# The sample tile's two halves side by side on the array: a hybrid decoder step on one Trainium2 core

## The chip, the cores and the metric

One core of a Trainium2 chip. The metric is the device time of one execution in microseconds, as the median of several runs. A core has five engines that run beside each other and meet at semaphores: TensorE (PE in the rows; its weight loads stand apart as PEld), VectorE (DVE), ScalarE (ACT), GpSimd (POOL) and SyncE (SP), which issues most of the DMA transfers.

## What is computed

One inference step of a decoder with two layers, for a prompt of 256 tokens and for 8 samples of 8 new tokens each. All 320 tokens share the weights, which are f32:

```python
# layer 0
a_val, a_gate, z, xbc, dt = split(norm(x) @ w_in)
ya = silu(layer_norm(causal_conv(a_val * sigmoid(a_gate))))
y = ssd_scan(xs, dt, a, b, c, h0) + d_skip * xs      # samples start from an old state h0
x = x + concat([ya, rms_norm(y * silu(z))]) @ w_out   # first output projection, 1536 x 1024
x = x + swiglu(norm(x))                               # 2816 inner columns
# layer 1
q, k, v, qi, ki, wi, din, bg, cg = split(norm(x) @ w_in1)
att = attention over the keys that an indexer chooses (64 of the prompt, 256 of a sample's pages)
x = x + concat([att, bg * conv(cg * din)]) @ w_out1   # second output projection, 1024 x 1024
x = x + top-2-of-8 mixture of experts(norm(x))
```

The new states of the samples (8 x 512 KB) and the other buffers are outputs too.

## The kernel before

**Tiles.** The 320 tokens are three tiles (`TILES`, line 39): 128 and 128 prompt tokens and 64 sample tokens. In a product whose result has the tokens on the partitions, a tile of tokens is the stationary operand of TensorE (one column of the array for each token) and up to 512 weight columns stream past it. For tile 2 this uses 64 of the array's 128 columns. Results accumulate in PSUM, which has 8 banks of 128 partitions x 512 words (`bank`, line 254). Each engine has its own program, written out by hand, and the programs meet at counted semaphores, so the order of the work is that of the text.

**Layer 0, old states.** After the scan, each of the 8 samples contributes its old state: `turn_old(b)` transposes it, ScalarE copies the two halves out of PSUM (`old_state`, line 1058), and `from_old(b)` (line 1583) multiplies the padded C of the samples (64 stationary columns) with each of the two head groups, into rows 0 to 63 of banks 3 and 4 (`CARRIED`, line 595). `h_oldT` is one buffer, so the copies of sample b wait for the matmuls of b - 1. VectorE's `gated(2)` reads both banks.

**Layer 0, output projection.** `mix_out(h, i, blocks)` (line 1664) multiplies tile i by column half h of the weights (12 blocks of 128 rows) into a bank of its own (`MIX`, line 596). The order before: half 0 of tiles 0, 1, 2, then half 1 of tiles 0, 1, 2, its first 8 blocks and then its last 4. Tile 2 has to wait for its results to be turned (`turn_results(2)`). Between groups of four blocks stand the updates of the 8 states, `carry(b)` on TensorE (line 1653) and on VectorE (line 2449: a mask of the sample, then eight operations on the state); `CARRY` (line 598) lists after which group each stands. GpSimd stores a state when it is done (line 868). VectorE adds a finished half to x in `add_mixed` (line 2460). Weight pieces 7 and 8 are half 0, pieces 9 and 10 half 1; SyncE loads piece 9 when the old states are done (line 700).

**Behind it.** Norm, then ScalarE splits hT (line 1106), which waits for the norm and for all stored states. The feed-forward streams its weights in 11 steps through three slots of SBUF (`ff_step`, line 705; step j in slot j % 3), of which the first wait for the projection (lines 738 to 741) and the others for the step before in the same slot. Then the pieces of layer 1's input weights are loaded over the same slots (line 747).

**Layer 1.** `token_major` (line 1758) makes the token pieces: piece 0 (324 columns: indexer queries and key), piece 5 (256: keys and values) and, after the indexer's products, piece 1 (512: queries). ScalarE copies each tile out of its bank (lines 1146, 1154, 1185). When the indexer's products are done (`dots_mm`), SyncE starts to load the 128 pages of cached keys (line 753). The indexer's sum (line 1831) and its products (line 1820) are the places where the kernel already writes to several groups of PSUM rows in turns.

**Layer 1, output projection.** `out_part(i, h, b, parts)` (line 1948) has two parts, of the short convolution (1) and of the attention (0). For tile 2 part 1 is made early: half 0 into bank 4, then, after VectorE's maximum of the first pair of samples (`nmx_ready`, since bank 7 holds its scores), half 1 into bank 7. Part 0 of tile 2 is made last, into banks 4 and 5, behind the last attention. VectorE adds each half to x (`add_out`, line 2739). The mixture of experts follows; its weights stream through a ring of seven buffers.

Of the kernel before, what the change touches and what calls it, by code (L numbers as in the profile page):

```python
# [32 lines left out]
KD = D // P  # L33
# [152 lines left out]
def step_program(nc, inp, out):  # L186
    with ExitStack() as ctx:
# [196 lines left out]

        def slot(s):

            o = RING + s * STEP
            return at(o, KD, FS), at(o + KD * FS, KD, FS), at(o + 2 * KD * FS, 2, D)

        def to_split(kind, m):  # L390

            g, u, dn = slot(m // 2 % NSLOT0)
# [144 lines left out]
        LANDED = [("weights0", 48 * 4), ("weights1", 48 * 4), ("weights2", 48 * 3)] + \  # L537
# [127 lines left out]
        def _(sp):  # L665
# [39 lines left out]
            def ff_step(names, e, j):  # L705

                s_ = j % (NSLOT0 if e is None else NSLOT)
                g, u, dn = slot(s_)
                if e is not None:


                    j = (j - 3) % NSTEP
# [34 lines left out]
            for (p, c0, nc_), (signal, last) in zip(pieces1, (("ff_used", 9), ("ff_used", 9), ("ff_used", 10), ("ff_used", 11),  # L747
# [188 lines left out]
        def _(act):  # L936
# [171 lines left out]
            def split_hi(kind, m):  # L1108
                if kind == "gu":
                    if m % 2 == 0:  # L1110
                        act.wait_ge(sem(f"weights{m // 2 % NSLOT0}"), 48 * (m // 2 // NSLOT0 + 1))
# [42 lines left out]
            for i, t0, n in TILES:  # L1154
                act.wait_ge(sem("tok_mm"), i + 4)
                copy(tok[0:n, i, 512:768], bank(KV[i])[0:n, 0:256], "tok_ready")
# [28 lines left out]
            for i, t0, n in TILES:  # L1185
                act.wait_ge(sem("tok_mm"), i + 7)
                copy(tok[0:n, i, 0:512], bank(i)[0:n, :], "tok_ready")
# [189 lines left out]
        def _(pe):  # L1377
# [286 lines left out]
            def mix_out(h, i, blocks):  # L1664

                t0, n = TILES[i][1:]
                for at_, k in enumerate(blocks):
                    q = k // 8
                    ins = mm(bank(MIX[h, i])[0:n, :], mixT[:, k, t0:t0 + n], piece(7 + 2 * h + q)[:, k % 8, :],
                             q == 0 and at_ == 0, k == 11)  # L1670
                    if at_ % 4 == 3 and (h, i, k // 4 * 4 if h else at_ // 4 * 4) in CARRY:
                        carry(CARRY.index((h, i, k // 4 * 4 if h else at_ // 4 * 4)))
                return ins

            y_first = [4, 5, 6, 7, 0, 1, 2, 3, 8, 9, 10, 11]
            for i in range(3):
                if i == 0:
                    arrived(7)
                    arrived(8)
                    pe.wait_ge(sem("h_oldT_ready"), 2 * NB)  # L1680
                    pe.wait_ge(sem("mixT_ready"), 2)
                    pe.wait_ge(sem("ya_ready"), CA)
                elif i == 1:
                    pe.wait_ge(sem("mixT_ready"), 4)
                else:
                    turn_results(2)
                    pe.wait_ge(sem("mixT_ready"), 6)
                mix_out(0, i, y_first).then_inc(sem("mix_out_mm"), 1)
            arrived(9)
            for i in range(3):  # L1690
                ins = mix_out(1, i, range(8))
            ins.then_inc(sem("mix_out_mm"), 1)
            arrived(10)
            for i in range(3):
                mix_out(1, i, range(8, 12)).then_inc(sem("mix_out_mm"), 1)
# [260 lines left out]

            def mask(q):
# [95 lines left out]
            for h in range(2):  # L2053
                out_part(2, h, 4 + h, (0,))
# [138 lines left out]
        def _(dve):  # L2193
# [150 lines left out]
            def gated(i):  # L2344
# [3 lines left out]
                if i:  # L2348
# [5 lines left out]
                    for g in range(2):  # L2354
                        own.mark(dve.tensor_tensor(y[i][0:n, 8 * g:8 * g + 8, :], bank((AROW if i == 1 else CARRIED)[g], 8, HP)[0:n],
# [104 lines left out]
            def add_mixed(h, i):  # L2460

                n = TILES[i][2]
                dve.wait_ge(sem("mix_out_mm"), 4 * h + i + 1)
                v = x[0:n, i, 512 * h:512 * h + 512]
                dve.tensor_tensor(v, v, bank(MIX[h, i])[0:n, :], ALU.add).then_inc(sem("x_ready"), 1)  # L2465

            add_mixed(0, 0)
            add_mixed(0, 1)
# [5 lines left out]
            for i in range(3):  # L2474
                add_mixed(1, i)
# [263 lines left out]
            def add_out(n, i, h, b_):  # L2739

                rows_ = TILES[i][2]
# [273 lines left out]
```

## Time and profile before

| | |
|---|---|
| Median of 3 runs | 1779.2 us (1777.1 to 1780.0) |
| Span of the profiled execution, first to last instruction | 1772.3 us |
| Own time of the profiled execution | not listed apart from the runs |
| TensorE busy, matmuls | 1661.9 us, 94% |
| VectorE busy | 1211.9 us, 68% |
| ScalarE busy | 839.2 us, 47% |
| DMA traffic | 385.81 MB, 218 GB/s in the mean |
| Mean granted clock of TensorE, as a share of 2.4 GHz | 0.963 |

All times of rows are microseconds from the start of the span. The old states run at 205 to 250, the first output projection at 250 to 331, the feed-forward at 350 to 588, the token pieces at 603 to 627 and 653 to 675, the attention to 888 with the second output projection in it, and the mixture of experts from about 943 to the end. An f32 matmul appears as two records, each with a weight load of its own. Records of one engine that overlap are counted once in busy time, and the duration of one record includes its way through the array.

### The profile page before, as it was taken

The numbers are of one execution on the slowest core, as the hardware profiler recorded it, in microseconds if no ns is written. First come the engines' busy times: TensorE is split into PE (matmuls) and PEld (weight loads), VectorE is DVE, ScalarE is ACT, GpSimd is POOL, SyncE is SP. The second block draws the span as 40 slices with busy tenths as digits, with TensorE's granted clock in tenths as the row PEclk, the third lists the DMA queues.
The fourth block names the chain that finished last, engine by engine and source line by source line (L and its number), as shares of the span: only waits on it lengthen the run. The fifth ranks groups of instructions, "written<-read, shape, count | busy, mean of one in ns | idle before, by whom it ended". The sixth has DMA issues, their size and how long they took to land.

```text
span 1772.3 us, 21621 instructions
## 1 busy us (share of the span) xinstructions
PE 1661.9 (94%) x7992; PEld 1277.8 (72%) x7992; DVE 1211.9 (68%) x1543; ACT 839.2 (47%) x875; POOL 134.0 (8%) x215
## 2 busy tenths in 40 slices
PE   5999999699999899878979999999999999999994
PEld 4664745399999656653757888888888888888883
DVE  1598543444444369983338899788887888788883
ACT  2014520233332231452226776776767676776761
POOL 3001101000000001635200000000000000000000
PEclk9999699899999999989979999999999999999997
DMA  8420312755552222552146999999999999999991
GB/s 291 143 96 14 90 60 60 249 164 169 166 167 102 96 74 80 148 150 62 34 166 232 332 398 320 325 340 360 367 315 335 321 389 320 328 357 337 378 316 55
DMA packets 174468, 385.81 MB, mean 218 GB/s; under 512 B 29574, under 2 KB 78855, under 8 KB 174234
## 3 DMA queue, kind: packets, MB, share of 16 engines
q1 hardware_dynamic: 166674, 367.78, 59.1%
q0 software_dynamic: 7696, 16.69, 3.3%
q8 instruction: 65, 1.06, 0.2%
q14 instruction: 33, 0.27, 0.0%
HBM read 377.55 MB, written 7.19 MB: 217 GB/s over the span
## 4 chain that ended last, share of the span: by engine, by line
PE 85%; SPq 4%; DVE 4%; ACT 3%; issue 2%; DMA 1%; POOL 1%; POOLq 0%; ACTq 0%; DVEq 0%
PE psum L1379 78%; SPq L734 3%; PE psum L2107 1%; ACT arena L946 1%; DVE parts L2884 1%; PE psum L1588 1%; DMA arena<-state_conv_b 1%; SPq L729 1%; SPq L731 1%; PE psum L1542 1%; PE psum L1387 0%; PE psum L1580 0%; DVE arena L2928 0%; ACT parts L1306 0%; ACT zone L1227 0%
## 5 line engine op out<-in xcount | busy, mean ns | idle before, releaser
L1379 PE MATMUL psum<-parts 128*128 128x512 f32 (+2 forms) x5076 | 1034.4, 365 | 20.0 <-DVE parts L2487 8.4
L1379 PEld LDWEIGHTS psum<-parts 128*128 128x128 f32 x5076 | 867.6, 188 | 174.3 <-issue 17.2
L2884 DVE TENSOR_TENSOR parts<-arena,parts 128x2048 fp32r<-128x2048 f32 (+1 forms) x280 | 603.9, 2168 | 107.2 <-ACT parts L1306 106.0
L1306 ACT ACTIVATE parts<-arena 128x2048 fp32r<-128x2048 f32 (+1 forms) x280 | 509.7, 1822 | 219.6 <-PE psum L1379 207.7
L1379 PE MATMUL psum<-arena 128*128 128x320 f32 (+13 forms) x1264 | 315.8, 410 | 7.5 <-DVE zone L2685 2.8
L1379 PEld LDWEIGHTS psum<-arena 128*128 128x128 f32 (+3 forms) x1264 | 198.5, 187 | 114.9 <-issue 60.2
L1379 PE MATMUL psum<-arena,zone 128*128 128x512 f32 (+7 forms) x510 | 147.9, 507 | 2.2 <-ACT arena L946 1.4
L1379 PEld LDWEIGHTS psum<-arena,zone 128*128 128x128 f32 (+4 forms) x510 | 69.9, 180 | 67.6 <-issue 60.6
L1117 ACT ACTIVATE parts<-arena 128x1024 fp32r<-128x1024 f32 x66 | 67.4, 1057 | 98.8 <-PE psum L1379 98.8
L946 ACT ACTIVATE arena<-psum 128x512 f32<-128x512 f32 (+6 forms) x108 | 59.4, 590 | 95.7 <-PE psum L1975 33.2
L2487 DVE TENSOR_TENSOR parts<-arena,parts 128x1024 fp32r<-128x1024 f32 x66 | 78.6, 1223 | 22.2 <-ACT parts L1117 22.2
L2501 DVE TENSOR_TENSOR arena<-arena,psum 128x320 f32<-128x320 f32 x22 | 10.7, 488 | 101.8 <-PE psum L1379 101.8
L2233 DVE SCALAR_TENSOR_TENSOR zone<-zone,arena 128x256 f32<-128x256 f32 x248 | 75.1, 372 | 0.0
L815 POOL DMA_DIRECT2D y_prompt<-arena x1 | 0.8, 762 | 836.4 <-issue 836.4
L946 ACT ACTIVATE zone<-psum 128x512 f32<-128x512 f32 (+13 forms) x67 | 25.8, 419 | 80.2 <-PE psum L1379 70.5
L885 POOL DMA_DIRECT2D arena<-cache_v x96 | 54.6, 569 | 60.8 <-issue 59.8
L942 ACT ACTIVATE zone<-arena 128x1024 f32<-128x1024 f32 (+1 forms) x9 | 9.4, 1046 | 83.5 <-DVE arena L2465 75.2
L2702 DVE MAX8 zone<-zone 128x8 f32<-128x1032 f32 x31 | 38.2, 1231 | 0.8
L2703 DVE MATCH_REPLACE8 zone<-zone 128x1032 f32<-128x1032 f32 x31 | 37.7, 1217 | 0.0
L1100 ACT ACTIVATE arena<-psum 128x320 f32<-128x320 f32 x22 | 9.6, 437 | 57.0 <-PE psum L1379 57.0
L2928 DVE SCALAR_TENSOR_TENSOR arena<-psum,zone,arena 128x512 f32<-128x512 f32 (+1 forms) x48 | 35.3, 742 | 0.9 <-PE psum L1379 0.8
L2954 DVE TENSOR_TENSOR parts<-psum,parts 128x1024 fp32r<-128x1024 f32 (+1 forms) x24 | 27.1, 1128 | 0.0
(387 smaller groups left out, 929.6 us busy)
## 6 DMA issues: line engine op xcount, KB each, us to landing
arena<-o_we_down SPq DMA_DIRECT2D x88, 1024.0 KB, 5.5
arena<-o_we_gate SPq DMA_DIRECT2D x64, 1024.0 KB, 6.2
arena<-o_we_up SPq DMA_DIRECT2D x64, 1024.0 KB, 5.6
arena<-o_we_gate SPq DMA_DIRECT2D x32, 768.0 KB, 4.3
arena<-o_we_up SPq DMA_DIRECT2D x32, 768.0 KB, 4.4
arena<-e_w_in SPq DMA_DIRECT2D x7, 2048.0 KB, 18.5
arena<-e_w_gate SPq DMA_DIRECT2D x11, 1024.0 KB, 5.5
arena<-e_w_up SPq DMA_DIRECT2D x11, 1024.0 KB, 8.0
```

The costliest lines, as they stand in the source:

```text
L734: sp.dma_start(buffer[b][:, ds(j4 * 4 + u, 1), :], src).then_inc(sem(f"pages_in{b // 2}"), 16)
L885: pool.dma_start(v_pages[b][:, ds(j4 * 4 + u, 1), :], inp["cache_v"][0, ds(page, 1)].rearrange("a p g d -> p a (g d)")).then_inc(values_se ...
L946: act.activation(dst, src, ACT.Copy).then_inc(sem(signal), 1)
L1117: ins = act.activation(upper, src, ACT.Copy)
L1306: act.activation(hi_piece(i, words), raw_piece(i, words), ACT.Copy).then_inc(behind("piece_hi"), 1)
L1379: return pe.matmul(dst, w, m, start=start, stop=stop)
L2233: ins = dve.scalar_tensor_tensor(dst, src, taps[:, j:j + 1], dst, ALU.mult, ALU.add)
L2487: ins = dve.tensor_tensor(rest, src, upper.bitcast(F32), ALU.subtract)
L2702: own.link(dve.max(eight, left))
L2703: own.link(dve.match_replace(half_s, eight, left, TAKEN))
L2884: dve.tensor_tensor(lo_piece(i, words), raw_piece(i, words), hi_piece(i, words).bitcast(F32), ALU.subtract).then_inc(behind("piece_lo"), 1)
L2928: dve.scalar_tensor_tensor(v, bank(b_)[0:rows_, :], weight(i)[0:rows_], v, ALU.mult, ALU.add).then_inc(sem("back_added"), 1)
```

## The change

Wherever the 64 sample tokens are the stationary side, two results are made side by side: one in PSUM rows 0 to 63, the other in rows 64 to 127, with the matmuls of the two in turns. It concerns the two head groups of the old states, the two column halves of both output projections, and the two halves of each token piece. Tile 2 of the first projection now does both halves in one pass, ahead of half 1 of the tiles 0 and 1, so pieces 9 and 10 are awaited before it. The states' updates are spread anew. Feed-forward step j now lies in slot (j + 2) % 3, so that the first step can be loaded once half 0 is done. VectorE and ScalarE read the rows from 64 on; ScalarE takes tile 2's token pieces out in two copies. In the second projection part 1 of tile 2 no longer uses bank 7 and no longer waits for `nmx_ready`.

```diff
+        def slot_of(j):
+            return (j + NSLOT0 - 1) % NSLOT0
...
-        MIX = {(0, 0): 5, (0, 1): 6, (0, 2): 2, (1, 0): 7, (1, 1): 3, (1, 2): 4}
-        CARRY = [(0, 2, 0), (0, 2, 4), (0, 2, 8), (1, 0, 0), (1, 0, 4), (1, 1, 0), (1, 1, 4), (1, 2, 0)]
+        MIX = {(0, 0): (5, 0), (0, 1): (6, 0), (0, 2): (2, 0), (1, 2): (2, NS), (1, 0): (7, 0), (1, 1): (3, 0)}
+        CARRY = [(0, 2, 0), (0, 2, 1), (0, 2, 2), (1, 0, 0), (1, 0, 1), (1, 0, 2), (1, 1, 0), (1, 1, 1)]
...
-                    if j == 0:
+                    if j == 1:
                         sp.wait_ge(sem("h_stored0"), 64)
-                    sp.wait_ge(sem("mix_out_mm"), 4 if j == 0 else 7)
+                    sp.wait_ge(sem("mix_out_mm"), 3 if j == 0 else 5)
...
-            for (p, c0, nc_), (signal, last) in zip(pieces1, (("ff_used", 9), ("ff_used", 9), ("ff_used", 10), ("ff_used", 11),
+            for (p, c0, nc_), (signal, last) in zip(pieces1, (("ff_used", 10), ("ff_used", 10), ("ff_used", 11), ("ff_used", 11),
...
-                copy(tok[0:n, i, 768:1092], bank(i)[0:n, 0:324], "tok_ready")
+                if i == 2:
+                    act.activation(tok[0:n, i, 768:930], bank(i)[0:n, 0:162], ACT.Copy)
+                    copy(tok[0:n, i, 930:1092], bank(i)[NS:NS + n, 0:162], "tok_ready")
+                else:
+                    copy(tok[0:n, i, 768:1092], bank(i)[0:n, 0:324], "tok_ready")
...
-                    pe.matmul(bank(CARRIED[g])[0:NS, :], c_pad[:, g, b, :], h_oldT[:, 512 * g:512 * g + 512],
+                    pe.matmul(bank(CARRIED[g])[NS * g:NS * g + NS, :], c_pad[:, g, b, :], h_oldT[:, 512 * g:512 * g + 512],
...
+            def mix_out(i, halves):
                 t0, n = TILES[i][1:]
+                for at_, k in enumerate([4, 5, 6, 7, 0, 1, 2, 3, 8, 9, 10, 11]):
+                    for h in halves:
+                        b_, r0 = MIX[h, i]
+                        ins = mm(bank(b_)[r0:r0 + n, :], mixT[:, k, t0:t0 + n], piece(7 + 2 * h + k // 8)[:, k % 8, :],
+                                 at_ == 0, at_ == CA + KD - 1)
+                    if at_ % 4 == 3 and (halves[0], i, at_ // 4) in CARRY:
+                        carry(CARRY.index((halves[0], i, at_ // 4)))
+                ins.then_inc(sem("mix_out_mm"), 1)
...
+            mix_out(0, (0,))
+            pe.wait_ge(sem("mixT_ready"), 4)
+            mix_out(1, (0,))
+            turn_results(2)
             arrived(9)
             arrived(10)
+            pe.wait_ge(sem("mixT_ready"), 6)
+            mix_out(2, (0, 1))
+            mix_out(0, (1,))
+            mix_out(1, (1,))
...
+                    w = PIECE1_COLS[p] // (2 if i == 2 else 1)
                     for k in range(KD):
-                        ins = mm(bank(banks_[i])[0:n, 0:PIECE1_COLS[p]], hT[:, k, t0:t0 + n], piece1(p)[:, k, :],
-                                 k == 0, k == KD - 1)
+                        for u in range(PIECE1_COLS[p] // w):
+                            ins = mm(bank(banks_[i])[NS * u:NS * u + n, 0:w], hT[:, k, t0:t0 + n], piece1(p)[:, k, w * u:w * u + w],
+                                     k == 0, k == KD - 1)
...
+            def out_sample(part):
+                t0 = TILES[2][1]
+                for k in range(CA):
+                    for h in range(2):
+                        ins = mm(bank(4)[NS * h:NS * h + NS, :], mix1T[:, CA * part + k, t0:t0 + NS], out_piece(h, part)[:, k, :],
+                                 k == 0, k == CA - 1)
+                        if k == CA - 1:
+                            ins.then_inc(sem("out1_mm"), 1)
...
-            out_part(2, 0, 4, (1,))
-            pe.wait_ge(sem("nmx_ready"), 1)
-            out_part(2, 1, 7, (1,))
+            out_sample(1)
             mask(1)
             pe.wait_ge(sem("out1"), 64)
             pe.wait_ge(sem("att_ready"), 2)
-            pe.wait_ge(sem("x_ready"), 13)
+            pe.wait_ge(sem("x_ready"), 14)
             out_part(0, 0, 4, (0, 1))
             turn_pair(0)
-            pe.wait_ge(sem("x_ready"), 14)
             out_part(0, 1, 7, (0, 1))
...
-            for h in range(2):
-                out_part(2, h, 4 + h, (0,))
+            out_sample(0)
...
+            add_mixed(1, 0, 0)
+            add_mixed(2, 0, 1)
             for b in range(3):
                 carry(b)
-            add_mixed(0, 2)
-            for b in range(3, NB):
+            add_mixed(3, 0, 2)
+            add_mixed(3, 1, 2)
+            for b in range(3, 6):
                 carry(b)
-            for i in range(3):
-                add_mixed(1, i)
+            add_mixed(4, 1, 0)
+            for b in range(6, NB):
+                carry(b)
+            add_mixed(5, 1, 1)
```

## Rows read from the trace of the kernel before

**Rows 1.** The page: the span, and the chain that ended last by engine.

```profile
span 1772.3 us, 21621 instructions
PE 85%; SPq 4%; DVE 4%; ACT 3%; issue 2%; DMA 1%; POOL 1%; POOLq 0%; ACTq 0%; DVEq 0%
```

**Rows 2.** A stage's busy time: us, PE, PEld, DVE, ACT, POOL, clock, DMA share, GB/s.

```profile
1300.00:1500.00 200.00, 198.71 (x955) 164.84 (x954) 172.42 (x101) 143.05 (x94) 0.00 (x0) 1.00 0.95 344
```

**Rows 3.** The chain in order of time: start, us, what (x records).

```profile
250.49 20.80 PE psum L1379 x48
...
272.53 58.96 PE psum L1379 x224
...
603.21 24.21 PE psum L1379 x96
```

**Rows 4.** Timeline, SyncE's issues of the key pages.

```profile
650.54 106.31 SPq L734 DMA_DIRECT2D arena<-cache_k  x128
```

**Rows 5.** Groups by form, first projection (272.5 to 331.6): busy us, mean ns.

```profile
L1379 PE MATMUL psum<-arena,zone 128*128 128x512 f32 x48 | 21.9, 603 | 0.0
L1379 PE MATMUL psum<-arena,zone 128*64 128x512 f32 x48 | 21.9, 598 | 0.6 <-DVE zone L2395 0.6
```

**Rows 6.** Groups by form, indexer's products and sum (645.3 to 653.4).

```profile
L1379 PE MATMUL psum<-arena,zone 64*32 64x512 f32 x39 | 4.8, 594 | 0.0
L1831 PE MATMUL psum<-zone 128*64 128x512 f32 x16 | 3.8, 600 | 0.0
```

**Rows 7.** Groups by form, attention scores of one pair (748.9 to 755.4).

```profile
L1379 PE MATMUL psum<-arena 128*64 128x512 f32 x16 | 6.3, 599 | 2.1 <-DVE zone L2685 2.1
```

**Rows 8.** Timeline of ACT, the last sample's old state: start, us, instruction, [idle before].

```profile
247.85 0.60 ACT L946 ACTIVATE arena<-psum 128x512 f32<-128x512 f32 x1 [1.81 <-PE psum L1588]
248.71 0.60 ACT L946 ACTIVATE arena<-psum 128x512 f32<-128x512 f32 x1 [0.26 <-PE psum L1588]
```

**Rows 9.** DMA issues: count, KB each, median us from issue to landing.

```profile
arena<-e_w_out SPq DMA_DIRECT2D x2, 2048.0 KB, 8.0
...
s_ssm<-zone POOLq DMA_DIRECT2D x4, 512.0 KB, 4.3
```

**Rows 10.** Timeline, state updates: one sample's mask, and the last state's store.

```profile
292.07 0.34 DVE L2446 TENSOR_SCALAR arena<-arena 64x256 f32<-64x256 f32 x1
...
319.84 0.89 POOL L815 DMA_DIRECT2D s_ssm<-zone  x1 [4.67 <-DVE zone L2456]
```

**Rows 11.** Timeline, behind the first projection: its last addition, and the split of hT.

```profile
331.51 0.68 DVE L2465 TENSOR_TENSOR arena<-arena,psum 64x512 f32<-64x512 f32 x1 [2.89 <-PE psum L1379]
...
342.66 2.34 ACT L1106 ACTIVATE parts<-arena 128x2560 fp32r<-128x2560 f32 x1 [7.15 <-DVE arena L2209]
```

**Rows 12.** Groups by form, token pieces 0 and 5, tile 2 (603 to 627.5).

```profile
L1379 PE MATMUL psum<-arena 128*64 128x324 f32 x16 | 4.6, 439 | 0.0
L1379 PE MATMUL psum<-arena 128*64 128x256 f32 x16 | 3.7, 382 | 0.0
```

**Rows 13.** Line 1588 (old states), its weight loads: ns min/median/max.

```profile
L1588 PEld LDWEIGHTS psum<-arena x32: 133/136/137, 208.4 to 249.5; 128*64 128x64 f32 x32
```

**Rows 14.** Timeline, second projection, part 1 of tile 2, and the next mask.

```profile
812.69 5.05 PE L1379 MATMUL psum<-arena,zone 128*64 128x512 f32 x8
...
817.96 3.65 PE L1379 MATMUL psum<-arena,zone 128*64 128x512 f32 x8 [0.22 <-DVE zone L2760]
...
821.54 0.73 PE L1379 MATMUL psum<-parts 64*128 64x512 f32 x4
```

**Rows 15.** Timeline, second projection, part 0 of tile 2, and its last addition.

```profile
907.59 8.37 PE L1379 MATMUL psum<-arena,zone 128*64 128x512 f32 x15
...
916.00 0.68 DVE L2744 TENSOR_TENSOR arena<-arena,psum 64x512 f32<-64x512 f32 x1 [2.69 <-PE psum L1379]
```

**Rows 16.** PE alone, by stretch: us, busy (records), granted clock, DMA share, GB/s.

```profile
641.40:649.60 8.20, 8.20 (x81) 0.79 0.01 3
...
909.00:913.00 4.00, 4.00 (x8) 0.73 0.00 0
```

More of the change, by code:

```diff
@@ L390, in to_split @@
         def to_split(kind, m):
-            g, u, dn = slot(m // 2 % NSLOT0)
+            g, u, dn = slot(slot_of(m // 2))
             q = m % 2
@@ L1110, in split_hi @@
                     if m % 2 == 0:
-                        act.wait_ge(sem(f"weights{m // 2 % NSLOT0}"), 48 * (m // 2 // NSLOT0 + 1))
+                        act.wait_ge(sem(f"weights{slot_of(m // 2)}"), 48 * (m // 2 // NSLOT0 + 1))
                     if m >= 2:
@@ L1155, in _ @@
                 act.wait_ge(sem("tok_mm"), i + 4)
-                copy(tok[0:n, i, 512:768], bank(KV[i])[0:n, 0:256], "tok_ready")
+                if i == 2:
+                    act.activation(tok[0:n, i, 512:640], bank(KV[i])[0:n, 0:128], ACT.Copy)
+                    copy(tok[0:n, i, 640:768], bank(KV[i])[NS:NS + n, 0:128], "tok_ready")
+                else:
+                    copy(tok[0:n, i, 512:768], bank(KV[i])[0:n, 0:256], "tok_ready")
             act.wait_ge(sem("tok_ready"), 6)
@@ L1186, in _ @@
                 act.wait_ge(sem("tok_mm"), i + 7)
-                copy(tok[0:n, i, 0:512], bank(i)[0:n, :], "tok_ready")
+                if i == 2:
+                    act.activation(tok[0:n, i, 0:256], bank(i)[0:n, 0:256], ACT.Copy)
+                    copy(tok[0:n, i, 256:512], bank(i)[NS:NS + n, 0:256], "tok_ready")
+                else:
+                    copy(tok[0:n, i, 0:512], bank(i)[0:n, :], "tok_ready")
             act.wait_ge(sem("tok_ready"), 9)
@@ L1662, in carry @@
                 ins.then_inc(sem("h_add_mm"), 1)
-            def mix_out(h, i, blocks):
+            def mix_out(i, halves):
                 t0, n = TILES[i][1:]
[L1667 to L1673, printed above, removed]
@@ L1689, in _ @@
+                ins.then_inc(sem("mix_out_mm"), 1)
+            arrived(7)
+            arrived(8)
+            pe.wait_ge(sem("h_oldT_ready"), 2 * NB)
+            pe.wait_ge(sem("mixT_ready"), 2)
+            pe.wait_ge(sem("ya_ready"), CA)
+            mix_out(0, (0,))
+            pe.wait_ge(sem("mixT_ready"), 4)
+            mix_out(1, (0,))
+            turn_results(2)
             arrived(9)
-            for i in range(3):
-                ins = mix_out(1, i, range(8))
-            ins.then_inc(sem("mix_out_mm"), 1)
@@ L2354, in gated @@
                     for g in range(2):
-                        own.mark(dve.tensor_tensor(y[i][0:n, 8 * g:8 * g + 8, :], bank((AROW if i == 1 else CARRIED)[g], 8, HP)[0:n],
+                        r0 = NS * g if i == 2 else 0
+                        own.mark(dve.tensor_tensor(y[i][0:n, 8 * g:8 * g + 8, :],
+                                                   bank((AROW if i == 1 else CARRIED)[g], 8, HP)[r0:r0 + n],
                                                    per_head(e_cum[0:n, i, 8 * g:8 * g + 8], n), ALU.mult))
@@ L2458, in carry, with add_mixed @@
                                              ).then_inc(sem("h_new_ready"), 1)
-            def add_mixed(h, i):
+            def add_mixed(count, h, i):
                 n = TILES[i][2]
-                dve.wait_ge(sem("mix_out_mm"), 4 * h + i + 1)
+                b_, r0 = MIX[h, i]
+                dve.wait_ge(sem("mix_out_mm"), count)
                 v = x[0:n, i, 512 * h:512 * h + 512]
-                dve.tensor_tensor(v, v, bank(MIX[h, i])[0:n, :], ALU.add).then_inc(sem("x_ready"), 1)
-            add_mixed(0, 0)
-            add_mixed(0, 1)
+                dve.tensor_tensor(v, v, bank(b_)[r0:r0 + n, :], ALU.add).then_inc(sem("x_ready"), 1)
+            add_mixed(1, 0, 0)
+            add_mixed(2, 0, 1)
             for b in range(3):
                 carry(b)
-            add_mixed(0, 2)
-            for b in range(3, NB):
+            add_mixed(3, 0, 2)
+            add_mixed(3, 1, 2)
+            for b in range(3, 6):
                 carry(b)
-            for i in range(3):
-                add_mixed(1, i)
+            add_mixed(4, 1, 0)
+            for b in range(6, NB):
+                carry(b)
+            add_mixed(5, 1, 1)
             norm(1, vecD[:, :, 1])
@@ L2741, in add_out @@
                 rows_ = TILES[i][2]
+                r0 = NS * h if i == 2 else 0
                 dve.wait_ge(sem("out1_mm"), n)
                 v = x[0:rows_, i, 512 * h:512 * h + 512]
-                dve.tensor_tensor(v, v, bank(b_)[0:rows_, :], ALU.add).then_inc(sem("x_ready"), 1)
+                dve.tensor_tensor(v, v, bank(b_)[r0:r0 + rows_, :], ALU.add).then_inc(sem("x_ready"), 1)
             def mask_scores(q):
```

25 lines of the change are left out of this document (4 added, 21 removed).

## The prediction

> **What bounds the kernel now.** I read the page's chain of waits first: 85% of it is TensorE, 4% SyncE's queue, 4% VectorE [rows 1]. So a microsecond of TensorE work is worth a microsecond only where the chain is on TensorE, and the next question is where. The table by stage settles the second half: in the mixture of experts TensorE is busy 198.7 of 200 us at full clock while the DMA engines run at 0.95 [rows 2]. That stage has the same work before and after; it only moves with its start, so whatever is gained ahead of it arrives at the end. The chain in order of time then names the stages that the edit touches and that lie on it [rows 3]: the first output projection (20.8 us, then 59.0 us with the state updates in it) and the token pieces of layer 1 (24.2 us). From there the chain leaves TensorE: SyncE issues 128 loads of key pages in 106.3 us, starting when the indexer's products are done [rows 4]. The chain comes back to TensorE only behind the last of them.
>
> **What one matmul costs.** An f32 matmul stands in the trace as two records. 48 records of 512 columns took 20.8 us [rows 3], 0.43 us each, 0.86 us a matmul. The shape with 64 stationary columns is no cheaper: in the first output projection 48 of its records were busy 21.9 us, and so were 48 of the full shape [rows 5]. That is the waste which the edit attacks: half of the array's columns idle.
>
> **Do two halves run at once?** The kernel already has such pairs. The indexer's sum writes bank rows 0 to 63 and 64 to 127 in turns of two matmuls: its 16 records of 512 columns (and four tiny ones) took 3.8 us [rows 6], where 16 x 0.43 = 6.9 us would be needed one after the other, and 8 x 0.43 = 3.4 us in perfect pairs. Four 32-column groups do it as well: 39 records in 4.8 us [rows 6]. Where the halves are written four matmuls apart, as in the attention scores, 16 records take 6.3 us [rows 7], nearly the serial time. The edit alternates after every matmul, nearer still than the sum does, so I take full pairs: each pair 0.86 us instead of 1.72.
>
> **Part by part.**
>
> *Old states* (from_old, 8 pairs). Both matmuls of a sample run one after the other today, 1.72 us; all pairs perfect would give 8 x 0.86 = 6.9 us. But the second half waits for the second copy out of PSUM by ScalarE, 0.60 us each [rows 8], so where the copies are last a pair gains 0.86 - 0.60 = 0.26 us. Bounds 2.1 and 6.9. I take the middle, 0.56, for seven pairs (behind the first, ScalarE's decays are awaited anyway): **3.9 us**.
>
> *First output projection.* The sample tile's 24 matmuls become 12 pairs: 24 x 0.86 = 20.6 us becomes 10.3, a gain of **10.3 us**. Its place moves: both halves of tile 2 now come before tiles 0 and 1 of half 1. Four waits follow from that. (a) Weight piece 9 is wanted one tile earlier: only the 20.8 us of half 0 [rows 3] lie between its issue and its use. It lands 8.0 us after issue [rows 9]: nothing. (b) Each state update needs VectorE's eight operations and a new sample mask (0.34 us [rows 10]) between two updates; four pairs still last 3.4 us, as four matmuls did, so the spacing stays. Behind the third update VectorE now has two additions of 0.68 us in place of one [rows 11]; TensorE stalls some 0.2 us there, once; the bounds are 0 and a whole addition, 0.7. (c) The last update is now one group of four matmuls (3.4 us) ahead of the end, before it was four groups ahead (13.7 us). Its store to memory left at 319.8, 11.7 us before the last addition at 331.5 [rows 10, 11]; now it leaves about 1 us before. A store needs 4.3 us to land [rows 9], and the work that waits for it, ScalarE's split of hT, began 11.2 us after that addition [rows 11]. So it is covered by the norm between them, also at double its length, with 6 MB of weight loads started at that moment beside it; without that cover it would cost its landing, 4.3 to 8.6 us. (d) The first feed-forward weights are loaded earlier, into another slot; SyncE has nothing queued behind them that is needed sooner, and the pieces of layer 1 wait one feed-forward step longer, but are asked for far ahead of their use at 603 [rows 3]. Sum: **10.1 us**.
>
> *Token pieces.* Pieces 0 and 5 have 16 records each of 324 and 256 columns [rows 12], 16 x (324 + 256) / 512 x 0.43 = 7.8 us; in pairs 3.9 less. Against it: ScalarE takes the tile out in two copies, and the last of these is on the path (I take 0.2, with nothing and a whole copy of 0.60 [rows 8] as bounds), and a 128-column step of 0.11 us is shorter than a weight load of 0.136 [rows 13], so piece 5 may stay bound by loads (0.3). **3.4 us**. Piece 1 saves another 3.4 us of TensorE, but lies beside SyncE's 106.3 us of page issues [rows 4], so I cost it at nothing; if the pages were not last it would arrive.
>
> *Second output projection.* Part 1: the second half used to wait for VectorE's maximum, since it took bank 7: it began at 817.96, released by VectorE, and the first had needed 5.05 us [rows 14]. Both halves now run inside those 5.05 us. Then the prompt's part waits for two additions (2 x 0.68 [rows 11]) where it waited for 3.65 us of matmuls and 0.73 us of mask [rows 14]; the mask now runs beside the additions. 4.4 - 1.4 = 3.0, and 0.1 for hand-over: **2.9 us**. Part 0: 8.4 us of records [rows 15], the first 3.6 us at half clock (0.73 over 909 to 913 [rows 16]). In pairs: the same 3.6 us carry four steps, the other four take 1.7 us, 5.3 in all; both additions then follow, one more 0.68 behind the end: 8.4 - 5.3 - 0.7 = **2.4 us**. Bounds of each: 0 and 3.4.
>
> Sum: 3.9 + 10.1 + 3.4 + 2.9 + 2.4 = 22.7 us. The trace's span is 1772.3 us [rows 1], and the three runs have a median of 1779.2, so 6.9 us lie around the span (the profiled execution has no time of its own), which the edit doesn't touch. 1779.2 - 22.7 = **1756.5 us**. With all the upper bounds: 6.9 + 10.3 + 3.9 + 3.4 + 3.4 = 27.9, 1751.3; with the lower ones 2.1 + 9.6 = 11.7, 1767.5.
>
> **Rivals.**
>
> *A. Part of it is given back to clock and copies.* The stage behind the token pieces already runs at a mean granted clock of 0.79, part of it at 1.2 GHz [rows 16]; if denser pairs leave TensorE idle longer ahead of it, 4 more of its 8.2 us could run at half speed, which eats the 3.4 us; and old states at the copies' bound give 2.1. Then 22.7 - 3.4 - 1.8 = 17.5, and with the second projection at half 14.8: about 1764. For it: every stage touched has such waits close by. Against: the largest part, 10.1, lies in a stretch with no idle time.
>
> *B. Weight loads don't hide.* If loads for one half cannot run beside the other half's matmul, four loads of 0.136 us stand in each pair: 1.40 us in place of 1.72, and the gain falls to 0.32/0.86 of the sum, 8.4 us: 1771. Against: today's 0.43 us a record leaves no room for a load, and neither do the sum's eight steps in 3.8 us [rows 6, 13]. The Trainium skill, TensorE: Matmul & The Clock Gate, section Packing small matmuls, lists that loads overlap matmuls in flight only where the row group differs; both halves use all rows, so by it this rival would come true, and the trace disagrees.
>
> *C. One bank, one writer.* All pairs but the old states put both halves in one bank. If they exclude each other there, only old states gain: 1779.2 - 3.9 = 1775. Against: four column groups shared two banks, 39 x 0.43 / 4.8 = 3.5 at a time [rows 6]. The Trainium skill, TensorEngine Tiling (Array Packing), section Restrictions and Gotchas, forbids different row tiles the same bank at once; it says so of row tiles, and no run here shows that case.
>
> *D. Slower.* Nothing overlaps, and each change of half drains the array: a record lasts 598 ns against 430 of spacing [rows 5], so 0.17 us a change; 16 + 24 + 32 + 16 = 88 changes on the path make 15 us: 1794. It decides as soon as the halves don't overlap. Against it speaks the sum again [rows 6]. Without the drain this is the case in which the change doesn't do what it says, about 1779.5.
>
> **How the numbers follow.** Forecast 0.70, A 0.20, B 0.03, C 0.02, D 0.03, no overlap and no drain 0.02. The range runs from just under the upper bounds, 1750, to behind A, 1766; B, C and D lie outside. A measurement here tells about 0.2% (3.6 us) from no change. Forecast, A, B and C are faster by more than that, 0.95, of which I move 0.02 to no change for C's nearness: faster 0.93, same 0.04, slower 0.03.
>
> **What would show it.** The sample tile's rows in the first projection: 12 pairs in 10.3 us, two loads every 0.43 us; the chain's stretch from 250 to 331 ending near 317. Key pages starting 17 us earlier (3.9 + 10.1 + 3.4), not 21. Mixture start some 22 us earlier, and its length unchanged. ScalarE's split of hT still released by VectorE, not by a store. It is wrong if pair rows have the spacing of single ones, if SyncE's page loads don't start earlier by as much as TensorE, or if the mixture becomes longer.

## The result and the profile after

| | before | after |
|---|---|---|
| Median, first comparison | 1779.4 us (4 runs, 1777.1 to 1780.0) | **1756.3 us** (4 runs, 1754.8 to 1757.7) |
| Ratio, with 95% interval | | 0.9874 [0.9861, 0.9887] |
| Second comparison | 1778.9 us (13 runs) | 1755.7 us (4 runs), ratio 0.9870 [0.9854, 0.9887] |
| Span of the two profiled executions | 1772.3; 1774.4 | 1755.9; 1753.7 |

The change is 23.1 us faster (1.3%), against 22.7 us predicted: 1756.5 in [1750, 1766]. The kernel before against itself gave 0.9994 [0.9984, 1.0005].

The page of the kernel after, the span and the chain by engine:

```profile
span 1755.9 us, 21722 instructions
...
PE 84%; DVE 10%; ACT 3%; issue 1%; DMA 1%; POOL 1%; POOLq 0%; DVEq 0%; ACTq 0%
```

Against [rows 1], SyncE is gone from the chain and VectorE has its place and more: in this execution VectorE's choosing of keys ended later than the page loads. That is no effect of the edit: the second profile of the kernel before has this same chain line. Which of the two comes last differs between executions of one kernel: in the first profile before the first attention scores took 3.71 us, and TensorE then waited 3.08 us for a key page; in the second they took 6.35 us, and it waited for none. The mixture stage is what it was: from 1300 to 1500 us TensorE is busy 198.64 us at full clock, against 198.71 [rows 2].

The timeline of TensorE (start, us, operation, x records, idle before) in the changed stretch: one sample's old state, in the first profiles of the kernels before and after:

```profile
225.46 1.93 PE L1588 MATMUL psum<-arena 128*64 128x512 f32 x4
```

```profile
228.11 1.08 PE L1600 MATMUL psum<-arena 128*64 128x512 f32 x4
```

and the first of the sample tile's three blocks in the first projection, in the second profile after:

```profile
271.12 3.65 PE L1391 MATMUL psum<-arena,zone 128*64 128x512 f32 x16 [0.69 <-DVE zone L2412]
```

Four records of an old state take 1.08 us where they took 1.93. That doesn't all arrive: toward the end of this stage TensorE now waits for ScalarE at three places, 0.74 to 0.83 us each, where it waited 0.16 us or not at all before. These are the copies that gave the prediction its lower bound. Sixteen records of the sample tile take 3.65 us, as long as eight did [rows 5], and so do the other two blocks. Behind the third state update TensorE stalls 0.29 us for VectorE, the place where two additions now stand in place of one, predicted as 0.2.

What waits behind the projection, in the first profile (GpSimd's last store, VectorE's last addition, ScalarE's split of hT):

```profile
319.80 0.89 POOL L815 DMA_DIRECT2D s_ssm<-zone  x1 [4.72 <-DVE zone L2473]
```

```profile
320.88 0.69 DVE L2483 TENSOR_TENSOR arena<-arena,psum 128x512 f32<-128x512 f32 x1 [1.38 <-PE psum L1391]
```

```profile
332.05 2.34 ACT L1106 ACTIVATE parts<-arena 128x2560 fp32r<-128x2560 f32 x1 [7.16 <-DVE arena L2224]
```

The store now leaves 1.1 us ahead of the last addition (11.7 before [rows 10, 11]), and the split still starts 11.2 us behind that addition, released by VectorE.

To see where the time went, both profiles of each kernel were cut at the same records. Each length is the difference of two starts in TensorE's timeline or in the chain:

| Stage | first profiles, us | second profiles, us | predicted |
|---|---|---|---|
| start to the first old-state product (nothing changed) | 208.35 to 211.88, +3.5 | 205.51 to 209.39, +3.9 | 0 |
| old states | 42.07 to 37.97, -4.1 | 43.70 to 39.54, -4.2 | -3.9 |
| first projection to the token pieces | 352.79 to 342.93, -9.9 | 353.11 to 342.17, -10.9 | -10.1 |
| token pieces to the first score mask | 208.18 to 205.59, -2.6 | 209.07 to 205.30, -3.8 | -3.4 |
| second projection, part 1 | 10.81 to 9.60, -1.2 | 12.06 to 9.60, -2.5 | -2.9 |
| prompt's part to part 0 | 79.70 to 80.09, +0.4 | 80.55 to 80.03, -0.5 | 0 |
| part 0 to the first gather | 32.67 to 30.02, -2.7 | 32.68 to 30.01, -2.7 | -2.4 |
| mixture to the end | 837.73 to 837.82, +0.1 | 837.72 to 837.66, -0.1 | 0 |
| sum | -16.4 | -20.7 | -22.7 |

The table shows a loss of 3.5 to 3.9 us ahead of the first changed product (the front, below), in instructions that are the same in both kernels. The medians, 23.1 us apart, don't show it; without it the two pairs of profiles give -19.9 and -24.6. It is time at a lower clock, but not in the same place in the two pairs. In the first pair 384 early records take 99.83 us before and 101.52 after, and 40 records 9.17 and 10.87 (at a granted clock of 1.00 and 0.84). In the second pair the four records ahead of the old states take 1.94 us before and 3.73 after, and the 32 ahead of those 4.09 us before and 6.93, at half clock (1.2 GHz), after:

```profile
199.72 4.09 PE L1379 MATMUL psum<-arena,zone 128*128 128x64 f32 x32
```

```profile
199.01 6.93 PE L1391 MATMUL psum<-arena,zone 128*128 128x64 f32 x32
```

In the first pair these 32 take 6.93 in both kernels. All eleven profiles with the old states in pairs have 6.93 there; of the three with them apart (these two of before and an experiment below) two have 4.09 and one has 6.93. Three are too few to tell chance from an effect. If the front were an effect of the pairs, it would cancel what the old states gain, and putting them back would change nothing; the measurement of that is below.

### The profile page after: what moved, and what is told of

It reads as the page before. It is cut to its first block, busy times and chain, and to the rows that moved or that the text cites. A ratio compares the mean times of both kernels' runs of the same rounds, so it can differ in the third digit from the quotient of the medians.

```text
span 1755.9 us, 21722 instructions
## 1 busy us (share of the span) xinstructions
PE 1638.1 (93%) x8040; PEld 1273.8 (73%) x8040; DVE 1212.5 (69%) x1543; ACT 838.8 (48%) x878; POOL 134.0 (8%) x215
## 4 chain that ended last, share of the span: by engine, by line
PE 84%; DVE 10%; ACT 3%; issue 1%; DMA 1%; POOL 1%; POOLq 0%; DVEq 0%; ACTq 0%
PE psum L1391 78%; DVE zone L2724 2%; DVE zone L2723 2%; ACT arena L946 1%; PE psum L2122 1%; DVE parts L2906 1%; DMA arena<-state_conv_b 1%; PE psum L1554 1%; PE psum L1399 0%; PE psum L1592 0%; DVE zone L2604 0%; PE psum L1600 0%; DVE zone L2603 0%; DVE arena L2950 0%; ACT parts L1318 0%
## 5 line engine op out<-in xcount | busy, mean ns | idle before, releaser
L1391 PE MATMUL psum<-parts 128*128 128x512 f32 (+2 forms) x5076 | 1035.2, 366 | 19.9 <-DVE parts L2508 8.3
L1391 PE MATMUL psum<-arena,zone 128*128 128x512 f32 (+7 forms) x510 | 131.7, 504 | 3.5 <-ACT arena L946 1.4
L2522 DVE TENSOR_TENSOR arena<-arena,psum 128x320 f32<-128x320 f32 x22 | 10.7, 488 | 102.0 <-PE psum L1391 102.0
L946 ACT ACTIVATE zone<-psum 128x512 f32<-128x512 f32 (+14 forms) x67 | 25.4, 412 | 72.1 <-PE psum L1391 60.4
```

Source lines behind the costliest of these rows:

```text
L946: act.activation(dst, src, ACT.Copy).then_inc(sem(signal), 1)
L1391: return pe.matmul(dst, w, m, start=start, stop=stop)
```

## The experiments

The theory: the gain is that two column halves run at once, for which they must be neighbours in TensorE's queue, and it arrives where TensorE is on the chain. The rivals: the new order gained, nearness doesn't matter, or part of it is lost again to copies, page loads or the clock. Differences below are against 1756.0, the middle of the two medians of the changed kernel; the intervals of the ratios are 0.0014 to 0.0026 either way, 2.4 us or more, so a difference of under 3 us or so is not told from none by the medians alone, and the stage's own rows stand beside it.

**The order without the columns.**

```diff
-        MIX = {... (1, 2): (2, NS), ...}
+        MIX = {... (1, 2): (4, 0), ...}
```

> The changed kernel, with its order kept (half 0 and half 1 of the sample tile in turns after every matmul), but both halves on array columns 0 to 63, the second in bank 4 instead of the other column half of bank 2. If the gain of the first projection is that two column halves run at once, the sample tile's 48 records go back from 10.3 to about 20.6 us and the time rises by 10.3 us (bounds 8 to 12) over the changed kernel, to about 1766.5. If the new order or the earlier second half is what gained, it stays within 1 us of 1756.3.

1765.3 us (5 runs), ratio 0.9932 [0.9918, 0.9946]: 9.3 us back. TensorE's timeline:

```profile
270.71 7.05 PE L1391 MATMUL psum<-arena,zone 128*64 128x512 f32 x16 [0.69 <-DVE zone L2412]
```

7.05 us against 3.65, three times: 10.2. The order alone is worth nothing that these runs can tell, the column half is the gain. The second half went to another bank as well, but the bank isn't the cause: the old states use two banks in either kernel, and with the column half taken away (below) their four records are back at 1.93 us.

**Blocks of four.**

```diff
-                for at_, k in enumerate([4, 5, 6, 7, 0, 1, 2, 3, 8, 9, 10, 11]):
+                for j, first in enumerate((4, 0, 8)):
                     for h in halves:
...
+                        for k in range(first, first + 4):
...
```

> The changed kernel, with both column halves kept, but the halves taken in blocks of four matmuls (8 records) instead of after every matmul. If halves overlap only where they are near in TensorE's queue, the sample tile's 48 records take about what the attention scores need for their blocks of four (16 records in 6.3 us, so 18.9 us) and the time rises by 8 us (bounds 5 to 10) over the changed kernel, to about 1764.5. If nearness doesn't matter, 10.3 us and no change.

1763.6 us (5 runs), 0.9923 [0.9910, 0.9937]: 7.6 us back.

```profile
277.35 5.42 PE L1391 MATMUL psum<-arena,zone 128*64 128x512 f32 x16
```

Nearness matters, but it isn't all or nothing: 5.42 us lies about midway between 3.65 and 7.05. By these rows (1.77 more, three times) 5.3 us of the 7.6 come from here; the profiled execution took 1761.4, 5.4 above the changed kernel, so the rest may be spread between runs.

**Old states back on one column half.**

```diff
-                    pe.matmul(bank(CARRIED[g])[NS * g:NS * g + NS, :], c_pad[:, g, b, :], ...
+                    pe.matmul(bank(CARRIED[g])[0:NS, :], c_pad[:, g, b, :], ...
...
-                        r0 = NS * g if i == 2 else 0
+                        r0 = 0
```

> The changed kernel, with the old states alone put back: both head groups on array columns 0 to 63. My theory, by the two traces: each sample's four records go back from about 1.05 to 1.9 us and 4 us come back, 1760.3 (bounds 1758.4 to 1763.2, the ends of the prediction). Rival: ScalarE's copies set this stretch, so that only 2 us come back. A second rival: all of it is lost again in later waits, and nothing comes back.

1759.6 us (4 runs), 0.9899 [0.9884, 0.9914]: 3.6 us back. The medians don't tell the theory's 4 from the copies' 2, but the stage does: it is 43.72 us long in this run's profile, against 42.07 and 43.70 in the kernel before and 37.97 and 39.54 after. So the front isn't a price of the pairs, or only a part of it; with that error this is as far as the runs go.

**Second projection back.**

```diff
-            out_sample(1)
+            out_part(2, 0, 4, (1,))
+            pe.wait_ge(sem("nmx_ready"), 1)
+            out_part(2, 1, 7, (1,))
...
-            out_sample(0)
+            for h in range(2):
+                out_part(2, h, 4 + h, (0,))
...
```

> The changed kernel, with the second projection's sample tile put back in both parts: half 1 in a bank of its own and columns 0 to 63, behind half 0, and in part 1 behind VectorE's maximum. The prediction's terms give 2.9 + 2.4 = 5.3 us back, 1761.6. The two traces give less: 1.2 us for part 1, whose pairs ran at half clock (16 records in 6.2 us), and 2.2 for part 0, so 3.4 us and 1759.7. If part 1 gave nothing at all, 1758.5.

1761.6 us (4 runs), 0.9911 [0.9896, 0.9926]: 5.6 us back. That is nearer to the 5.3 of the prediction's terms than to the 3.4 read from the first pair of traces, and the stages of this run's profile agree: 12.05 us for part 1 (9.60 with pairs) and 32.68 from part 0 to the first gather (30.02), 5.1 together. In the first pair of traces the two kernels had met part 1 at different clocks. With both at half clock the comparison is this (the halves apart, then the pairs of the first profile after, then the pairs of a kernel whose clock had come back earlier):

```profile
797.37 9.51 PE L1391 MATMUL psum<-arena,zone 128*64 128x512 f32 x16
```

```profile
800.20 6.19 PE L1391 MATMUL psum<-arena,zone 128*64 128x512 f32 x16
```

```profile
798.67 5.00 PE L1387 MATMUL psum<-arena,zone 128*64 128x512 f32 x16
```

The last is the 5.05 us that the prediction took from [rows 14].

**Token piece 1 back, and pieces 0 and 5 back.**

```diff
-                    w = PIECE1_COLS[p] // (2 if i == 2 else 1)
+                    w = PIECE1_COLS[p] // (2 if i == 2 and p != 1 else 1)
```

and `p == 1` in the other, with ScalarE's copies to match.

> The changed kernel, with token piece 1 of the sample tile alone put back to 16 records of 512 columns on array columns 0 to 63 (pieces 0 and 5 stay in pairs). The prediction costs this at nothing, since it lies beside the page loads that SyncE issues one after the other: TensorE's 3.4 us more of work, no change in the time (within 1 us of 1756.3). Rival: the chain is on TensorE and VectorE here since the change, and 3.4 us come back, 1759.7.

> The changed kernel, with token pieces 0 and 5 of the sample tile alone put back (piece 1 stays in pairs). The prediction's term is 3.4 us, the two traces show 3.85 for this stretch: 1759.7 to 1760.2. If the key products and the choosing that follow are the limit whenever they start, part of it is lost on the way and less comes back, as the traces suggest (a lead of 16.6 us at the first page load had become 13.0 at the second projection): down to 1756.3.

Piece 1 back: 1755.3 us (5 runs), 0.9873 [0.9854, 0.9892]: nothing, as predicted. TensorE's work did grow by 3.4 us there (stretch behind the indexer's sum, piece 1 back, then the changed kernel), and the chain of that execution lay on SyncE's page issues (27% of it between 600 and 800). In both profiles of the changed kernel the chain lies on VectorE there, which scores and chooses keys from 625 us on, before piece 1 begins at 636.83; piece 1 lies beside that work as well. The two rows:

```profile
639.29 47.12 PE L1387 MATMUL psum<-arena 128*128 128x512 f32 x144
```

```profile
636.83 43.71 PE L1391 MATMUL psum<-arena 128*128 128x512 f32 x160
```

Pieces 0 and 5 back: 1759.7 us (5 runs), 0.9894 [0.9876, 0.9912]: 3.7 us, the whole term. Their stretch in the chain was 24.21 us [rows 3] and is 20.36 in both profiles after:

```profile
592.78 20.36 PE psum L1391 x128
```

**The same trick elsewhere.** The attention already writes both halves, so there the order alone was changed:

```diff
-                for b in (2 * q, 2 * q + 1):
-                    r0 = 64 * (b % 2)
-                    for c in range(4):
+                for c in range(4):
...
+                    for b in (2 * q, 2 * q + 1):
+                        r0 = 64 * (b % 2)
...
```

and likewise the two head groups in the prompt's scores and weighted values.

> The changed kernel, with the same trick applied by order alone where two halves are already written, but four matmuls or more apart: the attention scores of a pair of samples take turns after every matmul (16 records in 6.3 us today), so do the head groups of the prompt's weighted values (32 records in 3.35 us, two column halves), and the head groups of the prompt's scores (16 records in 2.96 us; two halves of the rows here, not of the columns). By nearness, the scores need some 3.6 us each and the weighted values 1.8: 4 x 2.7 + 2 x 1.6 = 14 us less, 1742 (the prompt's scores lie beside ScalarE's work and give nothing). Rival: ScalarE's copies and VectorE's choosing set the pace there, or the clock falls as TensorE waits longer, and half of it or nothing arrives, 1749 to 1756.

1750.1 us (6 runs, 1745.0 to 1757.6), 0.9846 [0.9820, 0.9872]: 6 us less by this median, under half of what was expected (its executions fall into two groups, of which more below). The records did what they should, and the waits grew:

```profile
758.91 1.98 PE L1391 MATMUL psum<-arena,zone 128*64 128x128 f32 x32 [0.69 <-ACT arena L946]
763.03 3.66 PE L1391 MATMUL psum<-arena 128*64 128x512 f32 x16 [2.14 <-DVE zone L2709]
774.47 3.77 PE L1897 MATMUL psum<-arena,zone 128*128 128x128 f32 x16 [7.71 <-ACT zone L1239]
```

3.66 us for the scores' 16 records ([rows 7]: 6.3) and 1.98 for the weighted values' 32 (3.35 before). But the wait for VectorE ahead of the scores went from 0.76 to 2.14 us, and the one for ScalarE, which follows VectorE's choosing, from 5.27 to 7.71.

The gate z of layer 0 has two sample halves too:

```diff
-                    ins = mm(bank(5 + g % 3)[0:n, :], hT[:, k, t0:t0 + n], piece(5 + h)[:, k, :], k == 0, k == KD - 1)
+                    for u in range(2 if i == 2 else 1):
+                        ins = mm(bank(5 + g % 3)[NS * u:NS * u + n, :], hT[:, k, t0:t0 + n], piece(5 + h + u)[:, k, :], ...
...
-            z_group(5)
...
```

> The changed kernel, with the sample tile's two halves of the first layer's gate z also paired in one bank, at the place of the first of them: 16 records of 6.9 us and 16 of 8.8 us (the second at half clock) become 16 pairs of 0.43 us, 6.9 us in all. If TensorE alone sets this stretch, 7 to 8.8 us less, 1748.5. VectorE's convolutions run without a gap until 9 us past that place in the trace and ScalarE's activations follow them, so I expect part of it only: 3 to 5 us, 1752. Rival: nothing, because VectorE is last.

1755.6 us (5 runs), 0.9873 [0.9855, 0.9892]: nothing, the rival. TensorE waits instead for VectorE's convolutions:

```profile
176.87 1.84 PE L1392 MATMUL psum<-zone,arena 128*128 128x128 f32 x6 [5.95 <-DVE zone L2298]
```

**Both kernels again.**

> The kernel before, unchanged, with a profile that has a time of its own. The prediction put 6.9 us around the span (1779.2 less 1772.3), though the span and the time came from different executions. If that was right, time less span is 6.9 us here; if the seven profiles taken since are a guide, it is 1.7 us, and the span of an execution near the median is about 1777. The ratio to itself shows what a comparison tells from no change: 1.000 within 0.002.

> The changed kernel, unchanged, beside the same runs of the kernel before as the next one, with a second profile: 1756.3 within 1.5 us. If the clock's fall ahead of the attention scores (10 records in 6.4 us in the first profile, 3.7 in the kernel before) belongs to the kernel, it is there again; if it is a matter of the single execution, the half-clock stretches may lie elsewhere, for instance at the indexer's dots (25 records in 2.1 us in the first profile, 3.7 in others).

The profiled execution of the kernel before took 1776.1 us with a span of 1774.4: 1.7 us lie around it, and the same in the kernel after (1755.5 and 1753.7). So the first profile of before was of an execution near 1774, some 5 us faster than its median. And the clock's fall belongs to the single execution. TensorE alone by stretch (us, busy, granted clock, DMA share, GB/s), the indexer's products of the changed kernel in its first profile and in its second, with the same work ahead of them (3.01 and 3.02 us busy of the 4 us before, at full clock):

```profile
622.00:630.00 8.00, 7.27 (x60) 1.00 0.00 0
```

```profile
620.30:628.30 8.00, 7.80 (x33) 0.63 0.00 0
```

It was the other way round in the kernel before (0.79 in the first profile [rows 16]; in the second 25 of these records took 2.08 us, not 3.69), and its first scores took 3.71 us in one profile and 6.35 in the other.

**Filling the waits.**

```diff
+            def fill(b_, count):
+                for _ in range(count):
+                    mm(bank(b_, 4, P), ident, ident.unsqueeze(1).to_broadcast([P, 4, P]), True, True)
...
+            pe.wait_ge(sem("tails1_ready"), 2)
+            fill(7, 6)
             pe.wait_ge(sem("s_p_taken"), 1)
-            pe.wait_ge(sem("tails1_ready"), 2)
...
+            fill(4, 2)
             pe.wait_ge(sem("s_kept"), 8)
```

and five more such places.

> The kernel with the attention in turns, and with matmuls of the identity, whose results nobody reads, put into TensorE's waits (6 ahead of the first scores, 7 ahead of the prompt's second weighted values, 1 and 2 around the last scores, 4, 2 and 2 between the last additions and the first gather), sized from the waits in that kernel's trace. If those stretches lose time because TensorE waited before them and its clock fell to 1.2 GHz, part 1 of the second projection goes from 6.2 to 3.7 us and the gather from 7.9 to about 5.2, with smaller gains between: 6 to 8 us less, 1743. Rival: the fillers don't change the clock, and where they run at half speed they outlast the waits: no change or up to 5 us more than 1750.

1756.4 us (5 runs, 1748.3 to 1759.3), 0.9878 [0.9862, 0.9895]: no gain over the unfilled kernel, by the medians a loss of 6 us. The profiled execution was the fastest of the five. Part 1 of the second projection, in this profile and then in that of the next experiment's kernel, which has no fillers:

```profile
791.12 3.65 PE L1391 MATMUL psum<-arena,zone 128*64 128x512 f32 x16
```

```profile
791.30 3.65 PE L1391 MATMUL psum<-arena,zone 128*64 128x512 f32 x16
```

Part 1 takes 3.65 us instead of 6.24, but since it does so without fillers too, the runs don't show that these held the clock. The first scores take 3.65 us instead of 6.18 and give nothing, since TensorE then waits 4.72 us for a key page instead of 3.23. Ahead of the gather the fillers run at half clock themselves (four records in 3.78 us) and the gather starts 0.3 us later behind the products before it. The second weighted values, some way behind seven fillers, took 3.68 us, as in that kernel without fillers, and 1.98 in the attention in turns. What the slower four executions lost wasn't profiled.

**The attention without the row halves.** The prompt's scores back in their old order, the rest as in the attention in turns.

> The kernel with the attention in turns, less the one part of it that pairs halves of the rows: the prompt's scores keep their old order (16 records in 2.96 us instead of 2.0). They lie beside page loads and ScalarE's work, so by the trace nothing changes: 1750, in the spread of that kernel's runs (1745 to 1757.6), and in any case under the 1756 of the changed kernel. If the prompt's scores had a part in the gain, 1752.

1757.2 us (5 runs, 1746.9 to 1758.1), 0.9866 [0.9843, 0.9889]: not what was expected, but one of its five executions took 1746.9, so this is no verdict on the prompt's scores. The profile is of a slower one (1757.2), and the difference stands in one place, behind the same 3.35 us wait (this kernel, then the attention in turns):

```profile
869.63 6.93 PE L1391 MATMUL psum<-arena 128*128 128x64 f32 x32
```

```profile
872.85 4.11 PE L1391 MATMUL psum<-arena 128*128 128x64 f32 x32
```

From here to part 0 it is 15.11 us at half clock and 8.48 at mostly full clock, 6.6 us apart. The three kernels with the attention in turns had 16 executions: six from 1745.0 to 1750.8, ten from 1755.7 to 1759.3, none between; their common median is 1756.1. In each of the three kernels the faster executions are those with the higher mean granted clock (0.956 to 0.960 against 0.952 and 0.953 in the two without fillers, 0.963 against 0.957 to 0.960 with them). So no version was found that surely beats the changed kernel: the attention in turns does so in the executions with the higher clock.

## Why the prediction was right

- **Columns run at once.** Every stretch taken from the indexer's sum came out as forecast: 16 records in 3.65 us. Rivals B, C and D fall by that row, and the weight loads (0.14 us each, two every 0.43 us) hide though both halves use all rows. On this the trace contradicts the sentence that the prediction cites for rival B; the Trainium skill, PSUM — Partial Sum Buffer, section PSUM bank collisions raise a hardware error, says that different column tiles may use one bank at once in disjoint partitions, and there the trace agrees (both halves in bank 2, 3.65 us).
- **Old states, 3.9**: 4.1 and 4.2 in the profiles, 3.6 by putting them back. The middle between the copies and full pairs was a guess, and that it held is luck; that the copies hold some of the pairs is seen in the waits for ScalarE.
- **First projection, 10.1**: 9.9 and 10.9, and 9.3 by taking the columns away. The four waits behaved: the pieces were there, the stall was 0.29, the store was covered by the norm. The projection ended at 320.8 in the first profile after, not near 317, by the 3.5 of the front.
- **Token pieces, 3.4**: 3.85 in their own stretch, 3.7 by putting them back. The second copy took its part (ScalarE is awaited 0.81 us behind the pieces, 0.48 before); a limit by the loads, for which 0.3 was taken off, isn't seen. Piece 1 at nothing: nothing, but for half the reason given. In one profile of the kernel before SyncE's page loads are on the chain, in the other VectorE's choosing is, and piece 1 lies beside either. The page loads started 16.6 us earlier in the first profiles (650.54 to 633.92) against 17 forecast, but that was luck: the front's +3.5 was nearly cancelled by a clock that fell in one execution and not in the other. In the second profiles, with the clock the other way round, they start 12.1 us earlier (646.97 to 634.91).
- **Second projection, 2.9 and 2.4**: 5.6 together by putting both back. In the profiles part 1 gave 1.2 and 2.5, part 0 2.7. The term for part 1 assumed 5.05 us for the pairs, which holds where the clock is up for part of them; in both profiles after it was down (6.19 and 6.08), as it was in the second profile before. Behind the pairs the prompt's part began 1.6 us later, mask and additions together, against 1.4 and 0.1 forecast.
- **The sum.** The five parts put back singly give 9.3 + 3.6 + 5.6 + 3.7 - 0.8 = 21.4 of the 23.1. By their ratios instead of their medians, against 0.9872 for the changed kernel, they give 10.7 + 4.8 + 6.9 + 3.9 + 0.2 = 26.5. Both agree with 23.1 within the errors of five differences. The mixture began 16.5 and 20.6 us earlier in the two pairs of profiles, not 22; the front alone took 3.5 and 3.9 of it.
- **Wrong in the working, without effect**: 6.9 us around the span. It compared a span with the time of other executions; 1.7 is right. The terms were subtracted from the median, so the number stood.
- **Rival A** was half true: the clock does fall behind these waits, but it did so in the kernel before as well, and the medians show no cost in the balance. Its other half, old states at the copies' bound of 2.1, didn't come true.

## What to carry to other kernels

Where a stationary operand has 64 columns, put two such results on PSUM rows 0 to 63 and 64 to 127 and alternate after every matmul: here that halved the time, and blocks of four gave back about half of it. It pays where TensorE ends last; beside page loads and VectorE's choosing (piece 1) or behind VectorE's convolutions (gate z) it gave nothing. And before a difference of two traces is read as an effect, profile the same kernel twice: in the two kernels profiled twice, single stretches differed by up to 2.8 us, by their clock, with no edit in between.

## What the hardware showed that was not expected

- Two halves of the rows overlap as well: the prompt's scores (64 rows, 128 columns, the two head groups in different banks) went from 2.96 to 2.00 us for 16 records when they took turns (the kernel before, then the attention in turns). The old order also put two matmuls running into one bank; what that has to do with it wasn't separated.

```profile
737.46 2.96 PE L1379 MATMUL psum<-zone 64*128 64x256 f32 x16
```

```profile
720.57 2.00 PE L1391 MATMUL psum<-zone 64*128 64x256 f32 x16
```

- Blocks of four overlap partly: 16 records in 5.42 us, where the scores in the same pattern needed 6.3.
- The clock's fall isn't fixed by the program: the indexer's products of one kernel ran at a granted clock of 1.00 in one execution and began at half clock in another (0.63 over the 8 us). In two kernels that differ only in the order of the prompt's scores, far ahead, the same instructions behind the same 3.35 us wait ran at 0.50 and at 0.95, 6.6 us apart. The Trainium skill, TensorE: Matmul & The Clock Gate, section What's actually happening, says of a kernel's start that one kernel has different numbers of slow matmuls from run to run. These traces agree, and have it in the middle of a kernel too. What decides it in a given execution stays open.
